# Two layers of a hybrid attention and expert trunk: second expert slots of 16 rows gathered and turned together, and one value product of 512 columns for four heads

## The chip, the cores and the metric

The program runs on one core of one Trainium2 chip (trn2). The metric is the device time of one execution in microseconds, as the median of several runs of the same program. The profile is one execution of its own, with the start and end of every instruction; its span runs from the first to the last instruction.

## The reference, cut to what matters

512 tokens of width 1024 go through two layers. Each layer adds a mixer with two attentions (A: chunks with relative positions; B: a window of two chunks, eight query heads on two key heads) and then a feed-forward part. In layer 1 that part is a sum over eight experts, of which each token uses two. Inputs and weights are float32.

```python
def swa_sink_alibi_attention(q, k, v, sinks):          # B: 8 query heads, 2 key/value heads
    ...
    alibi = -slopes[:, :, None, None] * jnp.abs(dist)[None, None]
    scores = jnp.where(valid, scores + alibi[None, None], NEG_INF)
    m = jnp.maximum(jnp.max(scores, axis=-1, keepdims=True), sink)
    e = jnp.exp(scores - m)
    probs = e / (jnp.sum(e, axis=-1, keepdims=True) + jnp.exp(sink - m))
    out = jnp.einsum('bnhgqk,bnkhd->bnqhgd', probs.astype(v.dtype), vb)
...
def moe_swiglu(h, w_router, w_gate, w_up, w_down):
    logits = (h @ w_router).astype(jnp.float32)
    top_v, top_i = lax.top_k(logits, TOP_K)
    top_w = jax.nn.softmax(top_v, axis=-1)
    combine = jnp.sum(jax.nn.one_hot(top_i, N_EXPERTS) * top_w[..., None], axis=-2)
    for e in range(N_EXPERTS):
        out = out + combine[..., e:e + 1] * swiglu(h, w_gate[e], w_up[e], w_down[e])
```

## The kernel before

**Products in two parts.** Every float32 operand is split into a high part, which ScalarE copies (`..._hi`), and the rest, which VectorE (in places POOL) subtracts (`..._lo`). A product is three matmuls: high by high, low by high, high by low. So each weight unit of up to 128 x 1024 numbers is loaded by SP, split by ScalarE and VectorE, and then used by TensorE. Each engine runs its instructions in the order in which they are written; semaphores join them.

**Attention.** 64 ticks per layer take one step each: a head `hh` and a block of 128 queries `qb` (`step`, L391). In tick t, TensorE transposes the probabilities of step t-2 (L2145), makes the scores of step t (L2157, L2158), then half of a gate projection (three 512-column matmuls, L1978, L1979, L1983), then half of the value products of the pair of steps (t-4)//2 (L2177, L2178), then the gate's other half. VectorE adds the bias and takes the maximum (L1490, L1498), scales the probabilities of the step before (L1509) and subtracts the low parts of the transposed ones; every fourth tick it drains a gate (L1407), and every fourth it sums a head (L1532). ScalarE takes exponentials (L1100) and the transposed high parts (L1089). POOL subtracts half of the gates' weights (L728), splits finished heads (`head_hi`, `head_lo`, L766, L774) and, for B, writes one distance tile per head (`distance_tile`, L756, L758), each once the bias buffer is free. B's value products go head by head: `pair_products` (L411) gives per head two products in the even pair (256 and 128 columns) and three in the odd pair (256, 128 and 128), each with high and low probabilities.

**Experts.** Tokens are put into lists of rows per expert: a first slot of `P` = 128 rows and a second slot of `TAIL` = 32, `CAP` = 160 together. An expert with more than 128 tokens takes the two-slot branch, one with more than `CAP` tokens makes the kernel run second rounds (`MORE_SEC` = 24 further two-slot sections). POOL gathers the rows from DRAM into `xg` (`gather`, L895, L900), for each expert and both slots; where a second slot is empty it gathers two rows of it. TensorE turns them by eight transposes for each slot (`turn_rows`, L2342, L2345), ScalarE and VectorE split them into `xt`. In a section, both turns for the next expert are made during the down units (after the fifth and the eighth).

A two-slot section computes gate and up with the weights standing and the tokens moving (`feature_products`, L2377). `xt` holds, side by side, the second slot's high part, the first slot's high part, its low part, and the second slot's low part, so that

```python
E.matmul(ps[:, bank + b, 0:2 * CAP], hi_of(u)[:, at:at + P], xt[:, k, P - TAIL:3 * P + TAIL], ...)
mm = E.matmul(ps[:, bank + b, 0:CAP], lo_part(u)[:, at:at + P], xt[:, k, P - TAIL:2 * P], ...)
```

are 320 and 160 columns (L2384, L2386). A one-slot section has the tokens standing and the weights moving, six matmuls of 512 columns per full unit. The rows go back to DRAM by POOL and are mixed at the end; SP keeps up to twelve units of weights loading ahead. The first section starts behind the router: POOL's two gathers for expert 0, their turns, the first units; SP's loads of units 7 to 11 wait for these gathers.

Of the kernel before, what the change touches and what calls it, by code (L numbers as in the profile page):

```python
# [51 lines left out]
PT_BLOCKS = 10  # L52
# [11 lines left out]
TAIL = 32  # L64
# [8 lines left out]
def build_kernel(nc, xT, g_mix, w_in, b_gate, rel_ext, sinks, w_a, w_b, w_out, g_ffn, w_gu, w_down, w_router,  # L73
                 moe_gu, moe_down, g_ffn_row, g_final_row, out):
    ctx = ExitStack()
    with ctx:
# [44 lines left out]

        v_both = sb("v_both", [P, TT, 2 * N_V, P], F32R, attn)
# [14 lines left out]
        t_top = sb("t_top", [P, 3, 2, HALF_T], F32R, attn)  # L137
# [9 lines left out]
        t_low = sb("t_low", [P, 9, 2, HALF_T], F32R, ffn)  # L147
# [3 lines left out]
        def t_split(t, k2):  # L151

            if t == 3:
                return [a_both[:, KF - 2 + part, k2, :].rearrange("p (b c) -> p b c", c=HALF_T) for part in range(2)]
            at = [4 * t + 2 * part + k2 for part in range(2)]
            return [t_low[:, i, :, :] if i < 9 else t_top[:, i - 9, :, :] for i in at]
# [40 lines left out]
        most = sb("most", [P, 1], I32, routed)  # L197
        routed.close()
# [15 lines left out]
        sb("expert_pad", [P, D - P], F32, expert)  # L214
# [7 lines left out]
        last_parts = ((flat(at_hi), flat(at_lo)), (flat(at_both), y_last_lo[:]))  # L222
        last_hit = row_hit[:].rearrange("p (s t) c -> p s t c", s=SLOTS)
# [40 lines left out]
        bias_in, bias_masked, bias_ready = sem("bias_in"), sem("bias_masked"), sem("bias_ready")  # L264
        k_doubled = sem("k_doubled")
# [23 lines left out]
        xt_turned, xt_hi_ready, xt_lo_ready = sem("xt_turned"), sem("xt_hi_ready"), sem("xt_lo_ready")  # L289
        m_silu_ready, m_act_ready = sem("m_silu_ready"), sem("m_act_ready")  # L290
# [10 lines left out]
        y_back = [sem(f"y_back{m}") for m in range(2 * TT)]  # L301
        mixed, mix_step, sq_ready, root_ready, inv_ready, scaled, act_out, dve_out = sem("mixed"), sem("mix_step"), sem("sq_ready"), sem("root_ready"), sem("inv_ready"), sem("scaled"), sem("act_out"), sem("dve_out")
# [66 lines left out]
        TURN_BANKS, FIRST_TURN_BANKS = (0, 2), (0, 4)  # L369
# [21 lines left out]
        def step(s):  # L391
            hh, qb = s // TT, s % TT
            if hh < HEADS:
                return dict(hh=hh, qb=qb, a=True, rows=HD * (hh % 2), v=hh, keys=(k_hi[:, hh, :], k_lo[:, hh, :]),
                            k0=0, nk=(qb + 1) * P)
            j, g = (hh - HEADS) // 2, hh % 2
            k0 = max(qb - 1, 0) * P
            return dict(hh=hh, qb=qb, a=False, rows=HD * g, v=HEADS + g, head=j + 4 * g, keys=(kb_hi[:, g, :], kb_lo[:, g, :]),
                        k0=k0, nk=(qb + 1) * P - k0)
# [3 lines left out]
        def own_blocks(s):  # L403

            st = step(s)
            nb, q = st["nk"] // P, s % 2
            if st["qb"] < 2:
                return slice(q, q + 7 * (nb - 1) + 1, 7)
            b = 2 + 2 * (st["k0"] // P - (0 if st["a"] else 1)) + q
            return slice(b, b + 2 * (nb - 1) + 1, 2)  # L410

        def pair_products(p):
# [3 lines left out]
            if step(2 * p)["a"]:  # L416
                return [(0, 2, 2, 2), (1, 4, 2, 2), (2, 6, 2, 2), (3, 9, 3, 1)]
            return [(2, 4, 2, 2), (1, 2, 2, 1), (3, 7, 3, 1)]
# [112 lines left out]
        GATES_AT = {4 * g: g for g in range(N_GATE)}  # L531

# [13 lines left out]
        def y_tiles(hh):  # L546

            return q_both[:, hh // 2 * 2, :], q_both[:, hh // 2 * 2 + 1, :]

# [4 lines left out]
        def _(sp):  # L554
# [131 lines left out]
        def _(pool):  # L686
# [46 lines left out]
            def bias_rows(i):  # L733

                if i % HEADS:
                    pool.wait_ge(bias_ready, i // HEADS * 2 * HEADS + i % HEADS)
# [12 lines left out]
            def distance_tile(layer, hh):  # L749

                H = layer * 2 * HEADS + hh
                head = step(TT * hh)["head"]
                if hh == HEADS:
                    pool.wait_ge(consts, 3)
                pool.wait_ge(nmax_ready, TT * (H - 1))
# [1809 lines left out]
```

## Time and profile before

| | |
|---|---|
| median of 3 runs | 1550.81 us (1550.41 to 1554.85) |
| span of the profiled execution | 1550.1 us, the time of that execution from first to last instruction |
| TensorE busy | 1529.5 us, 99% |
| VectorE, ScalarE, POOL busy | 71%, 56%, 22% |
| chain that ended last | 93% TensorE |
| DMA | 265.79 MB, 171 GB/s in the mean |

The shares are means over the whole span. For one stage, the busy time of its own stretch counts. Matmuls overlap: the printed length of one is longer than what it adds, so what it costs is read from the start of one to the start of the next.

### The profile page before, as it was taken

The page shows a single profiled execution, that of the slowest core. Times are in us where ns is not written, and L with a number is a line of the kernel's source. Part 1 is how long each engine was busy: PE and PEld are TensorE (multiplying, and loading weights), DVE is VectorE, ACT ScalarE, POOL GpSimd, SP SyncE. Part 2 cuts the span into 40 slices and gives each one's busy share as a digit, 9 for nine tenths or more (in the row PEclk, how much of TensorE's full clock was granted, in tenths as well). Part 3 has the DMA queues.
Part 4 walks back from the last instruction along what each step waited for, and adds up shares of the span by engine and source line. Part 5 has one row for each costly group of instructions (what it writes and reads, how often), then busy time and mean ns, then how long its engine had stood idle before and what let it go on. Part 6 is the DMA issues. An engine that isn't in the chain of part 4 may idle for free.

```text
span 1550.1 us, 24600 instructions
## 1 busy us (share of the span) xinstructions
PE 1529.5 (99%) x8392; PEld 1321.4 (85%) x8393; DVE 1099.5 (71%) x1784; ACT 872.2 (56%) x1418; POOL 333.7 (22%) x350
## 2 busy tenths in 40 slices
PE   8999999999999999999999999999999999999997
PEld 6888888888999988887888888879898888889895
DVE  7657765758989963436657766776676998887587
ACT  5436665335445442224347764565576888886564
POOL 0204564003544600002015662010000011110000
PEclk9999999999999999999999999999999999999999
DMA  6732212242453233336322112519777999997773
GB/s 221 205 99 69 64 66 82 83 149 84 161 182 131 89 123 91 98 105 153 108 78 80 59 63 88 190 65 327 254 254 256 364 383 373 391 376 267 239 257 132
DMA packets 89793, 265.79 MB, mean 171 GB/s; under 512 B 12497, under 2 KB 22737, under 8 KB 89680
## 3 DMA queue, kind: packets, MB, share of 16 engines
q1 hardware_dynamic: 82864, 248.59, 47.0%
q0 software_dynamic: 6816, 15.74, 3.5%
q8 instruction: 65, 1.06, 0.3%
q14 instruction: 48, 0.39, 0.1%
HBM read 242.84 MB, written 19.83 MB: 169 GB/s over the span
## 4 chain that ended last, share of the span: by engine, by line
PE 93%; DVE 3%; ACT 1%; DMA 1%; issue 1%; SPq 0%; DVEq 0%; ACTq 0%; POOLq 0%
PE ps L1978 14%; PE ps L1983 14%; PE ps L1979 14%; PE ps L2384 8%; PE ps L2359 5%; PE ps L2361 5%; PE ps L2360 5%; PE ps L2386 3%; PE ps L2264 2%; PE ps L2265 2%; PE ps L2272 2%; PE ps L2145 2%; PE ps L2233 2%; PE ps L2234 2%; PE ps L2238 2%; PE ps L2178 1%
## 5 line engine op out<-in xcount | busy, mean ns | idle before, releaser
L973 ACT ACTIVATE w_hi<-raw 128x1024 fp32r<-128x1024 f32 (+1 forms) x124 | 129.3, 1043 | 214.2 <-PE ps L1983 211.1
L1978 PE MATMUL ps<-h_hi,w_hi 128*128 128x512 f32 x544 | 219.9, 404 | 1.0 <-DVE h_lo L1395 0.6
L1979 PE MATMUL ps<-h_lo,w_hi 128*128 128x512 f32 x544 | 212.9, 391 | 0.0
L1983 PE MATMUL ps<-h_hi,w_lo 128*128 128x512 f32 x544 | 212.7, 391 | 0.0
L1375 DVE TENSOR_TENSOR m_lo<-m_raw,m_hi 128x1024 fp32r<-128x1024 f32 x144 | 167.9, 1191 | 58.8 <-ACT m_hi L1016 50.9
L1370 DVE TENSOR_TENSOR w_lo<-raw,w_hi 128x1024 fp32r<-128x1024 f32 (+1 forms) x94 | 112.9, 1201 | 101.6 <-ACT w_hi L973 96.7
L1016 ACT ACTIVATE m_hi<-m_raw 128x1024 fp32r<-128x1024 f32 x144 | 145.3, 1031 | 54.2 <-PE ps L2358 25.9
L2384 PE MATMUL ps<-xt,m_hi 128*128 128x320 f32 x592 | 154.3, 347 | 0.3 <-issue 0.3
L2386 PE MATMUL ps<-xt,m_lo 128*128 128x160 f32 x592 | 140.3, 237 | 0.0
L1983 PEld LDWEIGHTS ps<-h_hi,w_lo 128*128 128x128 f32 x544 | 102.1, 188 | 22.4
L1375 DVE TENSOR_TENSOR m_lo<-h_rows,m_hi 128x1024 fp32r<-128x1024 f32 (+1 forms) x96 | 102.0, 1087 | 22.1 <-ACT m_hi L1016 21.7
L1978 PEld LDWEIGHTS ps<-h_hi,w_hi 128*128 128x128 f32 x544 | 102.6, 189 | 14.4 <-DVE h_lo L1395 1.0
L1979 PEld LDWEIGHTS ps<-h_lo,w_hi 128*128 128x128 f32 x544 | 102.9, 189 | 12.7 <-issue 0.7
L2386 PEld LDWEIGHTS ps<-xt,m_lo 128*128 128x128 f32 x592 | 113.1, 191 | 0.1
L1016 ACT ACTIVATE m_hi<-h_rows 128x1024 fp32r<-128x1024 f32 (+1 forms) x96 | 90.1, 951 | 40.8 <-PE ps L2358 19.7
L2384 PEld LDWEIGHTS ps<-xt,m_hi 128*128 128x128 f32 x592 | 111.1, 188 | 0.9 <-issue 0.8
L900 POOL DMA_INDIRECT xg<-h_dram,lists x18 | 23.9, 1328 | 350.8 <-PE ps L2345 280.7
L728 POOL TENSOR_TENSOR w_lo<-raw,w_hi 128x512 fp32r<-128x512 f32 x64 | 82.7, 1293 | 55.6 <-DVE probs L1509 54.8
L1089 ACT ACTIVATE pT_hi<-ps 128x256 fp32r<-128x256 f32 (+3 forms) x128 | 50.7, 396 | 40.2 <-PE ps L2145 37.2
L1978 PE MATMUL ps<-a_both,w_hi 128*128 128x512 f32 x176 | 68.5, 389 | 0.0
L1979 PE MATMUL ps<-a_both,w_hi 128*128 128x512 f32 x176 | 68.5, 389 | 0.0
L1983 PE MATMUL ps<-a_both,w_lo 128*128 128x512 f32 x176 | 68.5, 389 | 0.0
(371 smaller groups left out, 4066.9 us busy)
## 6 DMA issues: line engine op xcount, KB each, us to landing
m_raw<-moe_g SPq DMA_DIRECT2D x88, 512.0 KB, 5.4
raw<-w_in SPq DMA_DIRECT2D x68, 512.0 KB, 3.3
m_raw<-moe_down SPq DMA_DIRECT2D x56, 512.0 KB, 5.7
raw<-w_gu SPq DMA_DIRECT2D x44, 512.0 KB, 3.9
h_rows<-moe_g SPq DMA_DIRECT2D x32, 512.0 KB, 5.1
h_rows<-moe_g SPq DMA_DIRECT2D x32, 384.0 KB, 4.7
h_rows<-moe_down SPq DMA_DIRECT2D x24, 512.0 KB, 5.6
m_raw<-moe_g SPq DMA_DIRECT2D x24, 384.0 KB, 5.4
```

The costliest lines, as they stand in the source:

```text
L728: ins = pool.tensor_tensor(lo, raw[:, n % RAW, c0:c1], hi.bitcast(F32), ALU.subtract)
L973: A.activation(split_of(n, 0, cols)[0], raw[:, n % RAW, 0:cols], ACT.Copy).then_inc(hi_ready, 1)
L1016: A.activation(hi_of(u)[:, 0:cols], raw_of(u)[:, 0:cols], ACT.Copy).then_inc(m_hi_ready, 1)
L1370: V.tensor_tensor(lo, raw[:, n % RAW, 0:cols], hi.bitcast(F32), ALU.subtract).then_inc(lo_ready, 1)
L1375: V.tensor_tensor(lo_part(u)[:, 0:cols], raw_of(u)[:, 0:cols], hi_of(u)[:, 0:cols].bitcast(F32), ALU.subtract).then_inc(m_lo_ready, 1)
L1978: E.matmul(ps[:, bank, :], wh, hi, start=first, stop=False)
L1979: E.matmul(ps[:, bank, :], wh, lo, start=False, stop=False)
L1983: return E.matmul(ps[:, bank, :], wl, hi, start=False, stop=final)
L2359: E.matmul(out, hi[:, x, :], wh, start=start, stop=False)
L2360: E.matmul(out, hi[:, x, :], wl, start=False, stop=False)
L2384: E.matmul(ps[:, bank + b, 0:2 * CAP], hi_of(u)[:, at:at + P], xt[:, k, P - TAIL:3 * P + TAIL], start=k == 0, stop=False)
L2386: mm = E.matmul(ps[:, bank + b, 0:CAP], lo_part(u)[:, at:at + P], xt[:, k, P - TAIL:2 * P], start=False, stop=k == KD - 1)
```

## The change

Second slots hold 16 rows instead of 32 (`CAP` = 144). The second slots of all eight experts, 128 rows, are gathered at once: SP copies the eight lists one below the other into `tail_list`, POOL gathers into `tail_rows`, TensorE turns them by eight transposes after the first section's second unit, ScalarE and VectorE split them into `tail_hi` and `tail_lo`. For each later section POOL copies the 16 columns of that expert into `xt` (`put_tails`). Expert 0's own second slot is still gathered and turned as before.

In B, the steps are reordered: a group `hh` is now one query block and the four heads of one key head, and the value product is made for the group, 512 columns per key tile, in the second of its pairs. `PT_BLOCKS` grows to 16 for it. The eight distance tiles of a layer are written ahead, over A's finished values.

```diff
-PT_BLOCKS = 10
+PT_BLOCKS = 16
-TAIL = 32
+TAIL = 16
...
+        tail_hi = entry_hit[:].rearrange("p j c i -> p (j c i)").rearrange("p (k c) -> p k c", c=EXPERTS * TAIL)
+        tail_rows = y_stage[:, 1, :]
...
-            j, g = (hh - HEADS) // 2, hh % 2
+            (qb, g), j = divmod(hh - HEADS, 2), s % TT
             k0 = max(qb - 1, 0) * P
...
+        def group_block(hh):
+            return {HEADS: 10, HEADS + 1: 0}.get(hh, 8 * (1 - hh % 2))
...
+        DISTANCES_AT = {3: (0,), 4: (1, 2), 5: (3, 4), 6: (5, 6, 7)}
... SP
+            sp.wait_ge(lists_ready, 1)
+            for e in range(EXPERTS):
+                sp.dma_start(tail_list[e * TAIL:(e + 1) * TAIL, :], lists[0:TAIL, SLOTS * e + 1, 0:1]).then_inc(tail_listed, 16)
             for sl in range(SLOTS):
                 sp.wait_ge(xg_in[sl], 16)
... POOL
-            def distance_tile(layer, hh):
+            def distance_tile(layer, head):
+                tile = distance_of(head)
...
+                if head % 4 == 0:
+                    pool.wait_ge(pv_done, layer * STEPS // 2 + 6 * (head // 4 + 1))
+                pool.tensor_scalar(tile[:, 0:2 * P], alibi[:], -2.0 ** -(head + 1), None, ALU.mult)
+                pool.tensor_copy(tile[:, 2 * P:2 * P + 1], sink[:, layer, head:head + 1]).then_inc(distance_ready, 1)
...
-                for sl in range(SLOTS):
+                for sl in range(SLOTS if p == 0 or p >= N_SEC else 1):
...
+            def put_tails(p):
+                mine = slice(p * TAIL, (p + 1) * TAIL)
+                if p == 1:
+                    pool.wait_ge(tail_lo_ready, TAILS_TURNED)
+                pool.tensor_copy(xt[:, :, x_part(0, 1)], tail_hi[:, :, mine])
+                pool.tensor_copy(xt[:, :, x_part(1, 1)], tail_lo[:, :, mine]).then_inc(tail_put, 1)
+                pool.wait_ge(tail_put, p)
             def next_rows(p, second_round):
-                for sl in range(SLOTS):
-                    pool.wait_ge(xg_in[sl], 16 * (p + 2))
-                pool.wait_ge(xt_turned, 4 * (p + 2))
+                pool.wait_ge(xg_in[0], 16 * (p + 2))
+                pool.wait_ge(xt_turned, 2 * (p + 2))
+                if p + 1 < N_SEC:
+                    put_tails(p + 1)
...
             gather(0)
+            pool.wait_ge(tail_listed, 16 * EXPERTS)
+            pool.indirect_dma_start(out=tail_rows, out_offset=None, in_=h_dram,
+                                    in_offset=bass.IndirectOffsetOnAxis(ap=tail_list[:, 0:1], axis=0)).then_inc(tails_in, 16)
... ScalarE (VectorE likewise, with tail_lo)
             turned_x(0, 1, FIRST_TURN_BANKS)
+            for hb in range(2):
+                A.wait_ge(tail_turned, 2 + hb + 1)
+                A.activation(tail_hi[:, 4 * hb:4 * hb + 4, :], ps[:, TAIL_BANK + hb, :].rearrange("p (k c) -> p k c", c=P),
+                             ACT.Copy).then_inc(tail_hi_ready, 1)
...
-                    if u in TURN_X and not last:
-                        turned_x(i * 4 + 4 * (first + 1), TURN_X.index(u))
+                    if u == TURN_X[0] and not last:
+                        turned_x(i * 2 + 2 * (first + 1), 0)
+                    if u == TURN_X[1] and first == N_SEC:
+                        turned_x(i * 2 + (TAILS_TURNED + 2), 1)
... TensorE
+                        if hh >= HEADS and pair % 2:
+                            qb = step(2 * pair)["qb"]
+                            tiles = [kt for kt in (qb - 1, qb) if kt >= 0]
+                            if half == 0:
+                                E.wait_ge(pT_lo_ready, 2 * p + 2)
+                                E.wait_ge(y_added, layer * 2 * HEADS + hh - 1)
+                            if half < len(tiles):
+                                b = group_block(hh) + TT * half
+                                out, last_tile = ps[:, O_BANK + hh % 2, :], half == len(tiles) - 1
+                                p_hi, p_lo = (part[:, b:b + TT, :].rearrange("p b c -> p (b c)") for part in (pT_hi, pT_lo))
+                                E.matmul(out, v_both[:, tiles[half], v, :], p_hi, start=half == 0, stop=False)
+                                mm = E.matmul(out, v_both[:, tiles[half], v, :], p_lo, start=False, stop=last_tile)
+                                if last_tile:
+                                    mm.then_inc(pv_done, 2)
...
+            def turn_tails():
+                E.wait_ge(tails_in, 16)
+                for k in range(KD):
+                    tr = E.transpose(ps[:, TAIL_BANK + k // 4, (k % 4) * P:(k % 4 + 1) * P], tail_rows[:, k * P:(k + 1) * P], ident[:])
+                    if k % 4 == 3:
+                        tr.then_inc(tail_turned, 1)
... TensorE, in one_pass
-                elif slots == 1:
-                    E.wait_ge(xt_lo_ready, i * 4 + (4 * first + 2))
                 else:
-                    E.wait_ge(xt_lo_ready, i * 4 + (4 * first + 4))
+                    E.wait_ge(xt_lo_ready, i * 2 + (2 * first + 2))
+                    if first == N_SEC:
+                        E.wait_ge(tail_lo_ready, i * 2 + (TAILS_TURNED + 2))
+                    elif slots > 1:
+                        E.wait_ge(tail_put, i + first)
...
                             E.wait_ge(y_copied, i * SLOTS + (SLOTS * first + SLOTS))
+                            if opening:
+                                E.wait_ge(tail_lo_ready, TAILS_TURNED)
...
+                        if opening and slots > 1 and u == 1:
+                            turn_tails()
...
-                        if u in TURN_X and turn_next:
+                        if turn_next and u in (TURN_X if first == N_SEC else TURN_X[:1]):
```

## Rows read from the trace of the kernel before

**Rows 1.** The page's first part: busy us (share of the span) x instructions, by engine.
```profile
PE 1529.5 (99%) x8392; PEld 1321.4 (85%) x8393; DVE 1099.5 (71%) x1784; ACT 872.2 (56%) x1418; POOL 333.7 (22%) x350
```

**Rows 2.** Busy us by stretch: PE, PEld, DVE, ACT, POOL; clock, DMA share, GB/s.
```profile
200.00:240.00 40.00, 40.00 (x236) 34.14 (x235) 26.96 (x105) 27.63 (x72) 26.17 (x30) 1.00 0.21 67
1055.00:1095.00 40.00, 40.00 (x312) 40.00 (x311) 29.07 (x32) 26.09 (x39) 0.00 (x0) 1.00 0.90 320
1240.00:1280.00 40.00, 40.00 (x197) 34.62 (x195) 36.38 (x38) 34.38 (x42) 5.31 (x4) 1.00 1.00 384
```

**Rows 3.** TensorE in order of time, first and 79th pair of a two-slot section.
```profile
1064.78 0.35 PE L2384 MATMUL ps<-xt,m_hi 128*128 128x320 f32 x1
...
1084.93 0.35 PE L2384 MATMUL ps<-xt,m_hi 128*128 128x320 f32 x1
```

**Rows 4.** Groups by line and shape: the 320-column matmuls (busy us, mean ns | idle before).
```profile
L2384 PE MATMUL ps<-xt,m_hi 128*128 128x320 f32 x592 | 154.3, 347 | 0.3 <-issue 0.3
...
L2384 PE MATMUL ps<-xt,m_hi_last 128*128 128x320 f32 x112 | 30.3, 347 | 0.0
```

**Rows 5.** TensorE in order of time: six steps of 256, ten of 512 columns.
```profile
458.81 0.29 PE L2264 MATMUL ps<-h_hi,w_hi 128*128 128x256 f32 x1
...
459.54 0.28 PE L2264 MATMUL ps<-h_hi,w_hi 128*128 128x256 f32 x1
...
460.49 0.39 PE L2234 MATMUL ps<-h_lo,w_hi 128*128 128x512 f32 x1
...
462.77 0.39 PE L2234 MATMUL ps<-h_lo,w_hi 128*128 128x512 f32 x1
```

**Rows 6.** TensorE in attention's second half: half ticks from L1979 to L1979.
```profile
221.82 0.40 PE L1979 MATMUL ps<-h_lo,w_hi 128*128 128x512 f32 x1
...
222.28 0.22 PE L2177 MATMUL ps<-pT_hi,v_both 128*128 128x128 f32 x1
...
222.74 0.39 PE L1979 MATMUL ps<-h_lo,w_hi 128*128 128x512 f32 x1
...
223.78 0.39 PE L1979 MATMUL ps<-h_lo,w_hi 128*128 128x512 f32 x1
...
224.23 0.28 PE L2177 MATMUL ps<-pT_hi,v_both 128*128 128x256 f32 x1
...
224.70 0.40 PE L1979 MATMUL ps<-h_lo,w_hi 128*128 128x512 f32 x1
...
225.85 0.40 PE L1979 MATMUL ps<-h_lo,w_hi 128*128 128x512 f32 x1
...
226.99 0.39 PE L1979 MATMUL ps<-h_lo,w_hi 128*128 128x512 f32 x1
```

**Rows 7.** TensorE in a one-slot section: a second slot's turn between down products.
```profile
1384.02 0.39 PE L2361 MATMUL ps<-m_hi,at_lo 128*128 128x512 f32 x1
1384.25 1.03 PE L2345 MATMUL ps<-ident,xg 128*128 128x128 f32 x8
...
1385.35 0.40 PE L2360 MATMUL ps<-m_lo,at_hi 128*128 128x512 f32 x1
```

**Rows 8.** POOL in order of time: the first gathers of expert 0 and 1.
```profile
1043.09 1.05 POOL L900 DMA_INDIRECT xg<-h_dram,lists  x1 [6.58 <-DMA h_dram<-h_rows]
...
1051.11 0.94 POOL L900 DMA_INDIRECT xg<-h_dram,lists  x1 [5.77 <-PE ps L2345]
```

**Rows 9.** TensorE in order of time: the first matmul of the first section's third unit.
```profile
1055.22 0.35 PE L2384 MATMUL ps<-xt,m_hi 128*128 128x320 f32 x1
```

**Rows 10.** SP's issues in order of time: the loads behind the first gathers.
```profile
1048.12 1.76 SPq L573 DMA_DIRECT2D h_rows<-moe_g  x4
```

**Rows 11.** DMA queues from 1043 to 1048 us: packets, MB, share (the gathers' queue).
```profile
q0 software_dynamic: 192, 0.66, 40.8%
```

**Rows 12.** The same from 1055 to 1061 us.
```profile
q0 software_dynamic: 192, 0.66, 29.3%
```

**Rows 13.** DMA issues: a small copy, KB each, us to landing.
```profile
h_dram<-zeros POOLq DMA_DIRECT2D x1, 4.0 KB, 1.7
```

More of the change, by code:

```diff
@@ L548, in y_tiles, with y_places, y_summed @@
             return q_both[:, hh // 2 * 2, :], q_both[:, hh // 2 * 2 + 1, :]
+        def y_places(hh):
+            st = step(TT * hh)
+            rows = slice(st["rows"], st["rows"] + HD)
+            if st["a"]:
+                return [of[rows, :] for of in y_tiles(hh)]
+            mine = slice(st["qb"] * P, (st["qb"] + 1) * P)
+            return [q_both[rows, HEADS + part:2 * HEADS:2, mine] for part in range(2)]
+        def y_summed(hh):
+            st = step(TT * hh)
+            whole = y_sum[st["rows"]:st["rows"] + HD, :]
+            return whole if st["a"] else whole.rearrange("p (j c) -> p j c", c=P)
         block = ctx.enter_context(nc.Block())
@@ L826, in _ @@
                         bias_mask(layer * HEADS + hh + 4)
-                    elif hh + 4 < 2 * HEADS:
-                        distance_tile(layer, hh + 4)
+                    for head in DISTANCES_AT.get(hh, ()):
+                        distance_tile(layer, head)
                     if hh >= 0:
@@ L1825, in _ @@
             hit_ins.then_inc(last_rows_ready, 1)
+            for hb in range(2):
+                V.wait_ge(tail_hi_ready, 2 + hb + 1)
+                mine = slice(4 * hb, 4 * hb + 4)
+                lo_of(tail_lo[:, mine, :], ps[:, TAIL_BANK + hb, :].rearrange("p (k c) -> p k c", c=P),
+                      tail_hi[:, mine, :]).then_inc(tail_lo_ready, 1)
             def mix(t, c, base):
-                V.wait_ge(y_back[2 * t + c], 16 * (base + 1))
+                V.wait_ge(y_back[2 * t + c], X_TILE + 16 * (base + 1))
                 if c:
@@ L1871, in section @@
                             lo_of(lo, full, hi).then_inc(at_lo_ready, SLOTS // slots)
-                    if u in TURN_X and not last:
-                        turned_x(i * 4 + 4 * (first + 1), TURN_X.index(u))
+                    if u == TURN_X[0] and not last:
+                        turned_x(i * 2 + 2 * (first + 1), 0)
+                    if u == TURN_X[1] and first == N_SEC:
+                        turned_x(i * 2 + (TAILS_TURNED + 2), 1)
                 if last:
@@ L2167, in _ @@
                         v = step(2 * pair)["v"]
-                        products = pair_products(pair)
-                        if half == 0:
+                        products = pair_products(pair) if hh < HEADS else []
+                        if hh >= HEADS and pair % 2:
[12 more added lines that the diff above has]
+                                    mm.then_inc(pv_done, 2)
+                        if hh < HEADS and half == 0:
                             E.wait_ge(pT_lo_ready, 2 * p + 2)
@@ L2410, in one_pass @@
                         continue
-                    if u == 1 and slots == 1:
-                        E.wait_ge(xt_lo_ready, i * 4 + (4 * first + 4))
                     E.wait_ge(m_lo_ready, i * M_UNITS + (first * M_UNITS + u + 1))
```

147 lines of the change are left out of this document (82 added, 65 removed).

## The prediction, made before the change was run

> **What bounds the kernel now.** I read the page first, then the busy time by stretches, then the order of TensorE's instructions in each stage that the change touches. The page puts TensorE at 99% of the span [rows 1]. The stretches say that this is no average over unlike stages: in the second half of attention (200 to 240 us), in an expert with two slots (1055 to 1095) and in experts with one (1240 to 1280), TensorE is busy 40.00 of 40 us at a granted clock of 1.00, while VectorE and ScalarE stay at or under 91% and 86% [rows 2]. So a nanosecond taken from TensorE's stream is a nanosecond of the end, until something else stops it. What could: in the one-slot stretch the DMA engines are busy for all of it at 384 GB/s [rows 2], and the attention hands every score tile round three engines.
>
> A busy TensorE is still not one price per column. Where 256-column matmuls follow each other they start 0.73/6 = 0.122 us apart; 512-column ones 2.28/10 = 0.228 us apart [rows 5]. That is a slope of 0.106/256 = 0.415 ns per column. In attention a half tick is three 512-column gate matmuls (0.684 us by the same rows) and what lies between them. With two value matmuls of 128 columns it takes 0.92 us, with two of 256 columns also 0.92 us, with four of 128 columns 1.14 us [rows 6]. So a matmul of 128 columns costs the 0.11 to 0.12 us that one of 256 costs: there is a least time per matmul, and below about 256 columns narrowing gives nothing.
>
> **1. Sixteen instead of 32 columns for the second slot.** In a two-slot expert, each weight block makes one matmul of 320 columns and one of 160. Seventy-eight such pairs take 1084.93 - 1064.78 = 20.15 us, 0.258 us each [rows 3]; there are 592 + 112 = 704 of them, four experts of 176 [rows 4]. By the slope a 320-column matmul takes 0.122 + 64 x 0.000415 = 0.148 us, which leaves 0.110 us to the 160-column one: it sits on the least time. After the change the widths are 288 and 144. The first loses 32 x 0.415 = 13.3 ns, the second nothing, and 704 x 13.3 ns = **9.4 us**. The bounds: if the narrow one shrinks along the slope as well, 16 x 0.415 = 6.6 ns more, 14.1 us; if the pair is held by something that is not columns, 0. I take 9.4, since three rows put the least time at 0.11 us or above.
>
> The Trainium skill (TensorE: Matmul & The Clock Gate, section Back-to-back issue gap) gives a lone matmul a gap of its columns over 2.4 GHz plus some 2.5 ns, without a least time of that size. By it the pair would lose 48/2.4 = 20 ns, 14.1 us in all, and the whole sum would be 25.0 us instead of 20.3. The trace speaks against it for narrow matmuls (0.92 us with 128 and with 256 columns [rows 6]).
>
> The down products, the copies out of PSUM and the placing of the last expert keep their counts; VectorE's and ScalarE's tiles in these sections get a tenth shorter, off the path.
>
> **2. One turn of all second slots.** Before, each of the seven section changes turns the next expert's second slot with eight transposes, used or not. One such turn, set between 512-column matmuls, takes 1385.35 - 1384.02 = 1.33 us from one of them to the next but one, where 0.46 is theirs: 0.87 us [rows 7]. Seven go, one (all 128 rows at once, in the first section) is added: 6 x 0.87 = **5.3 us**. With them go, per section, two ScalarE and two VectorE splits and a POOL gather; in their place POOL copies two tiles of 128 elements per partition. TensorE waits for these copies only in a two-slot section and only at its start; they are queued behind the turn of the first slot at the fifth down unit, so at least seven units of six 0.228 us matmuls, 9 us, hide them. POOL's output moves are queued behind the copies; they start after the section's end anyway. If that cover failed, the cost would be the copies themselves, under 1 us for each of three sections.
>
> In the one-slot sections the same weights must now arrive in a section 0.87 us shorter, with the DMA engines already busy throughout. I cost this at nothing: TensorE shows no idle time there although loads, gathered rows and sent rows all run in the same stretch. The bound is those turns given back in the four sections, 3.5 us.
>
> **3. The tail list and the long gather in the opening.** SP gets eight copies of 16 words, POOL one gather of 128 rows, TensorE's third unit waits behind the turn. SP is free then: its next step, the loads of rows 10, waits for the first gathers anyway. Eight issues at about 0.44 us [rows 10] follow the lists, which are there before POOL's first gather at 1043.09 [rows 8]; a small copy lands 1.7 us after its issue [rows 13]. Estimate: the list is whole near 1046.5. The opening's two gathers, issued from 1043.09 on, have moved all their 192 packets before 1048 [rows 8, 11], so 4.9 us is enough for such a gather: the tails are in near 1051.4. TensorE wants them before its third unit, at 1055.22 [rows 9]. Cover 3.8 us, so I cost the wait at **0**. Behind the turn ScalarE and VectorE split it and only then go on with weight unit 6; units 2 to 5 (eight pairs each, 8 us) are split by then and cover that.
>
> The upper bound comes from the next gather. Issued at 1051.11, under the weight loads, its packets all fall between 1055 and 1061 [rows 8, 12], 10 us. Should the tail gather miss the time before SP's loads at 1048.12 [rows 10], it could land near 1058 to 1061: up to 5.8 us late.
>
> **4. Value products of 512 columns.** Per head, before, the four value half ticks hold 2 x 256, 2 x 128, 2 x 256 and 4 x 128 columns: 3 x (0.92 - 0.684) + (1.14 - 0.684) = 1.16 us [rows 5, 6]. After, a group is four heads at one query block. A group with two key tiles has four 512-column matmuls, 4 x 0.228 = 0.91 us; one with one tile has two, 0.46. Per layer eight heads cost 9.3 us, and six full and two short groups 6.4 us. Two layers: **5.8 us** less; with a half tick's base of 0.69 instead of 0.684 it is 5.4, so I take 5.6. Scores, transposes, exponentials and splits keep their number and width, only their order changes. The distance tiles move to POOL's fourth to seventh head steps (up to three at once); POOL is busy 26 of 40 us there before [rows 2], and a late tile stops only the first score of one head. The lower bound is 0: the products now all fall in two of every four ticks, so the other two get shorter, and it is in these that VectorE also drains the gates and sums a head. If VectorE or ScalarE can't follow the short ticks, the old pace stays.
>
> **Sum.** 9.4 + 5.3 + 5.6 = 20.3 us off TensorE's stream. The profiled execution spans 1550.1 us, with some 0.3 to 0.7 us around it against the two lower runs; the median shown is 1550.81. Forecast: 1550.8 - 20.3 = **1530.5 us**.
>
> **Rivals.** (a) *Every column pays*, the narrow matmul too: 4.7 us more, 1525.8. For it: the slope holds from 512 to 256. Against: 128 costs what 256 costs [rows 6]. (b) *The pair doesn't shrink*, its 0.258 us being set by two weight loads and not by columns: 9.4 less, 1539.9. Against: the second of the pair is already at 0.110, so the first is at 0.148, well over it. (c) *The tail gather is caught under the weight loads* in the opening: up to 5.8 us of waiting, 1536.3. For it: the next gather's 10 us [rows 8, 12]. The Trainium skill (DMA: Bandwidth & Descriptors, section Queues, rings and completion order) says that a DMA engine takes turns between its queues packet by packet. By that rule a gather under load would share the engines from its start; the trace differs, as no packet of that gather moves before 1055 [rows 12]. (d) *Attention keeps its pace*, the short ticks being bound by VectorE and ScalarE: 5.6 less, 1536.1. For it: 27 of 40 us on each, in uneven ticks; against: a third of their time is free [rows 2] and nothing there stops TensorE now. (e) *Slower: an expert overflows.* A first and second slot now hold 128 + 16 = 144 tokens instead of 160. From 145 tokens on any expert, the kernel enters its second rounds, 24 more two-slot sections with at least 176 x 0.245 = 43 us of pairs each: over 1000 us more. The reference's router, worked out on its own inputs, gives the experts 131, 132, 113, 119, 120, 126, 142 and 141 tokens, which is also why four sections use two slots. The margin is two tokens.
>
> **How the numbers follow.** The forecast gets 0.70, (a) 0.07, (b) 0.05, (c) 0.09, (d) 0.07, (e) 0.02. A range from 1525.5 to 1537 takes in the forecast with 3.5 us of one-slot turns lost, (a), (c) and (d); it leaves out (b), (e) and two losses together. A change of 0.3%, 4.7 us, is about what a measurement here can tell from none. All cases but (e) are faster by more; for several losses together I keep 0.03 each for no change and for slower.
>
> **What the profile after would show.** Step 1: pairs of 288 and 144 columns, 0.245 us apart, 704 of them; 0.238 would mean (a), 0.258 (b). Step 2: 80 transposes of gathered rows where there were 128, and TensorE still busy without a gap in the one-slot stretches; a gap there, behind a split that waited for a load, means the weights. Step 3: no idle time of TensorE ahead of the long turn behind the second unit; if there is one that a DMA ends, it is (c). Step 4: 56 value matmuls of 512 columns per hi and lo together in the two layers' second halves, and no idle time ahead of the probability transposes; idle time that VectorE's probabilities end is (d). Wrong altogether would be this reasoning if TensorE's busy share fell while its instructions shrank as told.

## The result, and the profile after

The changed kernel takes 1541.02 us (median of 4 runs, 1539.64 to 1542.74), the kernel before 1551.67 on the same chip: ratio 0.9931, interval 0.9917 to 0.9944. It is 10.7 us faster where 20.3 were forecast, and above the range. The profiled execution spans 1537.9 us.

The page's busy line of the changed kernel and, under it, the busy us of stretches (PE, PEld, DVE, ACT, POOL; clock, DMA share, GB/s); the first three stretches answer to [rows 1, 2]:

```profile
PE 1515.3 (99%) x8240; PEld 1303.2 (85%) x8241; DVE 1099.8 (72%) x1772; ACT 865.2 (56%) x1406; POOL 333.0 (22%) x358
```

```profile
200.00:240.00 40.00, 40.00 (x214) 33.29 (x213) 29.36 (x108) 28.78 (x75) 22.54 (x21) 1.00 0.19 66
1055.00:1095.00 40.00, 39.25 (x305) 39.09 (x305) 28.49 (x33) 27.03 (x42) 0.00 (x0) 0.96 0.79 277
1240.00:1280.00 40.00, 40.00 (x199) 34.58 (x198) 37.20 (x38) 34.93 (x42) 2.50 (x3) 1.00 1.01 392
1049.70:1052.80 3.10, 0.01 (x1) 0.00 (x0) 0.00 (x0) 0.00 (x0) 0.00 (x0) 0.82 0.99 365
1052.80:1058.30 5.50, 5.38 (x25) 5.39 (x25) 1.38 (x2) 1.19 (x2) 0.00 (x0) 0.50 1.03 419
```

TensorE is still at 99%, but no longer full everywhere: in the two-slot stretch it has 39.25 of 40 us at a clock of 0.96. The missing 0.75 us are a stop ahead of weight unit 6, shown below; the clock comes from the last stretch, 5.5 us at 0.50, its lower level of 1.2 GHz; and just ahead of both lie 3.1 us in which it does nothing.

TensorE in order of time (start, length, line, tiles, in brackets the idle time ahead and what ended it): a value product, the wait for the tail rows, two pairs behind it, the stop ahead of unit 6, the first two and the 79th pair [rows 3] of an undisturbed stretch, and two turns of first slots in one-slot sections.

```profile
223.76 0.40 PE L2249 MATMUL ps<-pT_hi,v_both 128*128 128x512 f32 x1
223.99 0.39 PE L2250 MATMUL ps<-pT_lo,v_both 128*128 128x512 f32 x1
...
1052.91 1.97 PE L2436 MATMUL ps<-ident,y_stage 128*128 128x128 f32 x8 [3.21 <-DMA y_stage<-h_dram,tail_list]
...
1057.31 0.54 PE L2475 MATMUL ps<-xt,m_hi 128*128 128x288 f32 x1
...
1057.77 0.54 PE L2475 MATMUL ps<-xt,m_hi 128*128 128x288 f32 x1
...
1065.17 0.40 PE L2475 MATMUL ps<-xt,m_hi 128*128 128x288 f32 x1 [0.75 <-DVE m_lo L1437]
...
1074.36 0.34 PE L2475 MATMUL ps<-xt,m_hi 128*128 128x288 f32 x1
1074.53 0.23 PE L2477 MATMUL ps<-xt,m_lo 128*128 128x144 f32 x1
1074.60 0.34 PE L2475 MATMUL ps<-xt,m_hi 128*128 128x288 f32 x1
...
1093.59 0.34 PE L2475 MATMUL ps<-xt,m_hi 128*128 128x288 f32 x1
...
1278.20 0.38 PE L2429 MATMUL ps<-ident,xg 128*128 128x128 f32 x2
...
1325.55 0.49 PE L2429 MATMUL ps<-ident,xg 128*128 128x128 f32 x3
```

Seventy-eight pairs take 19.23 us, 0.2465 us each (0.258 before). Two sections' turns lie 47.35 us apart (48.24 between the same turns before). Behind the wait a pair takes 1057.77 - 1057.31 = 0.46 us. What led to the wait is in the order of SP's issues and of POOL's, and ScalarE shows what followed:

```profile
1036.39 5.04 SPq L674 DMA_DIRECT2D tail_list<-lists  x8
1042.71 1.76 SPq L609 DMA_DIRECT2D h_rows<-moe_g  x4
```

```profile
1037.51 1.03 POOL L935 DMA_INDIRECT xg<-h_dram,lists  x1 [5.54 <-DMA h_dram<-h_rows]
...
1043.44 0.94 POOL L983 DMA_INDIRECT y_stage<-h_dram,tail_list  x1 [3.73 <-PE ps L2429]
```

```profile
1061.41 1.28 ACT L1329 ACT_TABLE_LOAD   x1 [5.89 <-issue]
1062.71 0.20 ACT L1329 ACTIVATE warm<-eps 128x1 f32<-128x1 f32 x1
1062.82 1.04 ACT L1069 ACTIVATE m_hi<-m_raw 128x1024 fp32r<-128x1024 f32 x1
```

The eight list copies take 0.63 us each, and the last one has landed at 1043.18. The tail gather follows at 1043.44. (Its bracket names TensorE, but in the kernel the list is all that it waits for, and in each of six kernels it starts 0.26 us after the list has landed.) SP has begun its weight loads at 1042.71, so the gather goes out 0.7 us behind them. And in the groups of DMA issues (KB each, us to landing) it needs 9.4 us:

```profile
y_stage<-h_dram,tail_list POOLq DMA_INDIRECT x1, 9.4
```

TensorE is through unit 1 at 1049.7 and waits until 1052.9. ScalarE then copies the tails and stands 5.9 us at the door of its loop ("issue": it waits for nothing that the profile shows), so that weight unit 6 is split late and TensorE stops again, 0.75 us.

**Where the 10 us are.** Attention, by its first and last probability transposes: 137.50 and 137.57 us per layer instead of 139.34 and 139.32, so 3.6 us of 5.6. First to last pair of the first section: 50.97 us instead of 45.24, where the later two-slot section, undisturbed, went from 45.17 to 43.11. The last two-slot section has a gap of 0.55 us ahead of its unit 6 and takes 43.88 us instead of 43.11. There VectorE is late: ScalarE has split unit 6 at 1459.92 (1458.88 + 1.04), VectorE begins on it at 1462.45.

```profile
1458.88 1.04 ACT L1069 ACTIVATE m_hi<-m_raw 128x1024 fp32r<-128x1024 f32 x1
```

```profile
1462.45 1.22 DVE L1437 TENSOR_TENSOR m_lo<-m_raw,m_hi 128x1024 fp32r<-128x1024 f32 x1 [5.77 <-ACT m_hi L1069]
```

### The profile page after: what moved, and what is told of

It is laid out like the page before. It is cut to its first block, busy times and chain, and to the rows that moved or that the text cites. A ratio compares the mean times of both kernels' runs of the same rounds, so it can differ in the third digit from the quotient of the medians.

```text
span 1537.9 us, 24159 instructions
## 1 busy us (share of the span) xinstructions
PE 1515.3 (99%) x8240; PEld 1303.2 (85%) x8241; DVE 1099.8 (72%) x1772; ACT 865.2 (56%) x1406; POOL 333.0 (22%) x358
## 4 chain that ended last, share of the span: by engine, by line
PE 91%; DVE 3%; DMA 2%; issue 1%; ACT 1%; DVEq 0%; SPq 0%; ACTq 0%; POOLq 0%
PE ps L2048 14%; PE ps L2049 14%; PE ps L2053 14%; PE ps L2475 7%; PE ps L2450 5%; PE ps L2452 5%; PE ps L2451 5%; PE ps L2477 3%; PE ps L2348 2%; PE ps L2356 2%; PE ps L2349 2%; PE ps L2215 2%; PE ps L2318 2%; PE ps L2317 2%; PE ps L2322 2%
## 5 line engine op out<-in xcount | busy, mean ns | idle before, releaser
L1069 ACT ACTIVATE m_hi<-m_raw 128x1024 fp32r<-128x1024 f32 x144 | 145.0, 1030 | 44.3 <-PE ps L2449 24.5
L2475 PE MATMUL ps<-xt,m_hi 128*128 128x288 f32 x592 | 149.5, 345 | 1.7 <-DVE m_lo L1437 1.3
L2477 PE MATMUL ps<-xt,m_lo 128*128 128x144 f32 x592 | 136.8, 231 | 0.0
L952 POOL CAST xt<-entry_hit 128x128 fp32r<-128x128 f32 x7 | 4.9, 705 | 287.7 <-PE ps L2429 287.7
```

The costliest lines, as they stand in the source:

```text
L1069: A.activation(hi_of(u)[:, 0:cols], raw_of(u)[:, 0:cols], ACT.Copy).then_inc(m_hi_ready, 1)
```

## The experiments

Of each run the first section's length from first to last wide matmul is given; it was 45.24 us before. The column "before" is the kernel before, measured beside that run on the same chip. An interval reaches some 2 us to each side, and the times of the changed kernel and of the runs come from several chips: against its own "before", a run's gain over the changed kernel is 0.6 to 1.5 us smaller than the plain difference that the text gives. So the arguments rest on stretches of the traces, which repeat closely (the undisturbed two-slot section takes 43.11 us in every kernel with the new widths).

| kernel | us | before | ratio (interval) | first section, us |
|---|---|---|---|---|
| the changed kernel | 1541.02 | 1551.67 | 0.9931 (0.9917 to 0.9944) | 50.97 |
| 1 experts_alone | 1541.45 | 1550.42 | 0.9943 (0.9929 to 0.9956) | 49.08 |
| 2 attention_alone | 1546.31 | 1550.42 | 0.9975 (0.9963 to 0.9986) | 45.25 |
| 3 loads_later | 1536.51 | 1550.42 | 0.9911 (0.9897 to 0.9924) | 47.97 |
| 4 tiles_on_scalar | 1537.25 | 1550.42 | 0.9913 (0.9900 to 0.9927) | 50.73 |
| 5 warm_wait | 1540.62 | 1551.05 | 0.9929 (0.9915 to 0.9942) | 52.88 |
| 6 hi_on_vector | 1538.72 | 1551.05 | 0.9922 (0.9908 to 0.9935) | 49.09 |
| 7 later_vector | 1533.16 | 1551.05 | 0.9888 (0.9873 to 0.9903) | 44.02 |
| 8 all_three | 1530.97 | 1551.05 | 0.9877 (0.9862 to 0.9892) | 44.02 |
| 9 experts_later | 1537.53 | 1550.18 | 0.9923 (0.9909 to 0.9937) | 44.03 |
| 10 lists_by_two | 1542.42 | 1550.18 | 0.9951 (0.9937 to 0.9965) | 48.23 |

**1 and 2. Each half alone.** Run 1 is the kernel before with the parts of the diff in SP, the experts and the tails; run 2 has the attention parts and the distance tiles.

> The kernel before with only the expert half of the change (tails of 16 rows, one tail gather for all experts), attention as before. Theory A (the expert half lost about half of its forecast in its opening, the attention half about a third of its own): experts give 6.5 to 8.5 us of the 14.7 that were forecast, so 1543 to 1545 us, with the 3 us wait for the tail rows and the half clock behind it in the trace. Rival B (the two halves disturb each other, for instance through the layout of the code or the memory): alone, the expert half gives its 14.7, so about 1537 us, without the long wait.

> The kernel before with only the attention half of the change. Theory A: 3.5 to 4 us less than before, 1547.5 to 1548.5 us, three multiplies of VectorE per layer that last 0.85 to 1.25 us instead of 0.2 to 0.45, and two gaps of 0.2 us of TensorE per layer ahead of the probability transposes. Rival B: 5.6 us less, 1546 us, no such gaps.

The halves gave 9.0 and 4.1 us, each a little more than theory A said, and run 2's time is nearer to that of rival B. The traces decide for theory A in both: run 1 has the wait for the tail rows (3.27 us) and seven pairs at the lower clock behind it, run 2 the long multiplies (0.86 to 1.28 us, three per layer) and the gaps behind them. Together the halves gave 2.4 us less than the two alone, which the intervals of the times can't tell from nothing. But in the traces run 1's first section is 1.9 us shorter than the changed kernel's. Part of this, the stop ahead of unit 6, needs both halves, as runs 6 and 9 show.

Run 2 has the first part of it already. Nothing holds ScalarE at tails there, and still it stands 6.80 us at the door of its loop (then the queue of that stretch, 1045 to 1051.2 us; an instruction packet carries code):

```profile
1052.05 1.28 ACT L1292 ACT_TABLE_LOAD   x1 [6.80 <-issue]
```

```profile
q14 instruction: 2, 0.02, 0.6%
```

It costs nothing in run 2, whose first section takes 45.25 us as before: ScalarE comes to the door at 1045.25 and is through early enough for unit 6.

**3. The loads held until the tail rows are in** (the changed kernel, SP):

```diff
+            sp.wait_ge(tails_in, 16)
             for u in range(M_EARLY, M_RAW):
```

> The changed kernel, SyncE holding its weight loads of the first expert until the tail rows are in. Theory A (the tail gather is late because it goes out behind the loads): it is issued at the same time as before, 1043.4, lands 4 to 5 us later at 1048 instead of 9.4 us later, before TensorE wants it at 1049.5; the 3.2 us wait and the half clock go, ScalarE's entry into the section is no longer held; 5 to 7 us less than the changed kernel, 1534 to 1536 us. Rival B (the gather of 128 rows takes 9 us by itself): lands at 1052.9 all the same, no gain, and the later loads cost up to 3 us more. Rival C: the gather is early, but the loads, now 5 us later, are waited for by the splits at units 7 to 12: gain of 2 to 4 us only.

The gather, by its tile (us from issue to landing), without loads beside it:

```profile
L984 POOL DMA_INDIRECT y_stage<-h_dram,tail_list x1: 947/947/947, 1043.4 to 1043.4; - x1
...
DMA to landing us min/median/max: 4.3/4.3/4.3
```

Same issue time, 4.3 us instead of 9.4: rival B falls, the loads were the cause. TensorE turns the tails at 1049.53 without a wait. But the gain is 4.5 us, not 5 to 7, since a wait appeared that theory A had ruled out:

```profile
1060.57 0.40 PE L2476 MATMUL ps<-xt,m_hi 128*128 128x288 f32 x1 [2.17 <-DVE m_lo L1438]
```

```profile
1056.81 1.28 ACT L1330 ACT_TABLE_LOAD   x1 [5.56 <-issue]
```

It is not rival C: the held loads are those of units 7 to 11, and unit 6 was loaded ahead of them. ScalarE again stands at the door of its loop, 5.56 us, and splits unit 6 only then. In this time the DMA engines carry code beside the loads (queues from 1050.7 to 1056: packets, MB, share):

```profile
q1 hardware_dynamic: 553, 2.02, 97.3%
q14 instruction: 2, 0.02, 0.8%
```

**4. The distance tiles on ScalarE** (the changed kernel; POOL's `distance_tile` goes, ScalarE has the same two operations, one tile every other tick):

```diff
-        DISTANCES_AT = {3: (0,), 4: (1, 2), 5: (3, 4), 6: (5, 6, 7)}
+        DISTANCES_AT = {17: 0, 19: 1, 21: 2, 23: 3, 29: 4, 31: 5, 33: 6, 35: 7}
...
+                A.activation(tile[:, 0:2 * P], alibi[:], ACT.Copy, scale=-2.0 ** -(head + 1))
+                A.activation(tile[:, 2 * P:2 * P + 1], sink[:, layer, head:head + 1], ACT.Copy).then_inc(distance_ready, 1)
...
+                    if tick in DISTANCES_AT:
+                        distance_tile(layer, DISTANCES_AT[tick])
```

> The changed kernel with the eight distance tiles of a layer made by ScalarE, one every other tick, instead of GpSimd. Theory A (GpSimd's tiles push its splits of the value sums onto VectorE's multiplies, which then last until GpSimd is done): no multiply over 0.62 us in attention, no gap of TensorE ahead of the probability transposes, 1.5 to 2 us less than the changed kernel over two layers, about 1539 us. Rival B (the gaps come from VectorE's shorter ticks in the second half, not from GpSimd): the gaps stay, within 0.5 us of the changed kernel. Rival C: ScalarE becomes late instead, new gaps ahead of the transposes, 1 to 3 us more.

What it is about, first in the changed kernel: VectorE and POOL in order of time, and the transpose that waited.

```profile
168.54 1.20 DVE L1571 TENSOR_SCALAR probs<-probs,stat 128x128 f32<-128x128 f32 x1
169.66 0.68 DVE L1441 TENSOR_TENSOR pT_lo<-ps,pT_hi 128x512 fp32r<-128x512 f32 x1
```

```profile
167.26 0.88 POOL L795 TENSOR_SCALAR distances<-alibi 128x256 f32<-128x256 f32 x1
168.10 0.18 POOL L796 COPY distances<-sink 128x1 f32<-128x1 f32 x1
168.37 1.28 POOL L810 TENSOR_TENSOR q_both<-y_sum,q_both 64x512 fp32r<-64x512 f32 x1
```

```profile
169.79 0.33 PE L2215 MATMUL ps<-ident,probs 128*128 128x128 f32 x1 [0.24 <-DVE probs L1571]
```

A multiply of 128 columns lasts 1.20 us: it begins 0.17 us after POOL's split of a head has begun and ends 0.09 us after that split has ended. The distance tile of 1.1 us ahead had pushed that split there. The multiplies of both layers, changed kernel first, then this one (ns min/median/max):

```profile
L1571 DVE TENSOR_SCALAR probs<-probs,stat x128: 285/354/1251, 113.7 to 933.1; 128x256 f32<-128x256 f32 x64, 128x128 f32<-128x128 f32 x32, 128x384 f32<-128x384 f32 x16, 128x512 f32<-128x512 f32 x16
```

```profile
L1568 DVE TENSOR_SCALAR probs<-probs,stat x128: 285/354/490, 114.7 to 932.0; 128x256 f32<-128x256 f32 x64, 128x128 f32<-128x128 f32 x32, 128x384 f32<-128x384 f32 x16, 128x512 f32<-128x512 f32 x16
```

None over 0.49 us is left, and no gap. Attention takes 136.42 and 136.54 us, 2.1 us less than in the changed kernel, as expected; rivals B and C fall. The whole gave 3.8 us; 0.8 of the rest is the gap in the last section, which is not there in this run, the remainder is within the spread of the changed kernel's times.

**5. TensorE kept busy in the wait** (the changed kernel):

```diff
                         if opening and slots > 1 and u == 1:
+                            keep_warm(13)
                             turn_tails()
```

> The changed kernel with 13 multiplications of an idle tile (3.0 us by the row of the same 13 ahead) between unit 1 and the turn of the tails, so that TensorE does not stand still while the tail rows are late. Theory A (the half clock behind the wait costs 1.75 us in 8 pairs and 0.75 us in the transposes, but ScalarE enters its loop's code only at 1061.4 whatever TensorE does, held by a code fetch behind the weight loads): the clock stays at 1.0, the pairs take 0.245 us throughout, and the idle of 0.75 us ahead of unit 6 grows to 2.5 to 3.5 us; gain 0 to 0.8 us. Rival B (the clock is a cost of its own): 2.5 us less than the changed kernel, 1538.5 us.

```profile
1050.60:1054.20 3.60, 3.13 (x16) 1.32 (x16) 0.00 (x0) 0.00 (x0) 0.00 (x0) 1.00 1.01 373
1065.10:1071.50 6.40, 6.40 (x28) 6.40 (x29) 5.78 (x6) 5.52 (x8) 0.00 (x0) 0.50 0.70 225
```

```profile
1065.10 0.61 PE L2475 MATMUL ps<-xt,m_hi 128*128 128x288 f32 x1 [2.06 <-DVE m_lo L1437]
```

The stretches are those of the idle matmuls and of the pairs behind unit 6's wait. The clock stayed at 1.00 through the wait for the tails, and the idle time moved to unit 6, 2.06 us, somewhat short of the expected 2.5 to 3.5. The gain of 0.4 us is less than the spread of either kernel; in the profiled execution, the slowest of five, the first section is even 1.9 us longer (52.88 us). Half of theory A was wrong: the clock fell after this second idle time instead, for 14 pairs. The 2.5 us of rival B did not come, but as the clock fell all the same, this run doesn't price the clock by itself. What it shows is that, while ScalarE is late, what is saved ahead of unit 6 is waited for there.

**6 and 7. VectorE copies the tails**, so that ScalarE goes into its loop at once; 6 on the changed kernel, 7 with the held loads of run 3.

```diff
-                A.activation(tail_hi[:, 4 * hb:4 * hb + 4, :], ps[:, TAIL_BANK + hb, :].rearrange("p (k c) -> p k c", c=P), ACT.Copy).then_inc(tail_hi_ready, 1)
+                V.tensor_copy(tail_hi[:, mine, :], ps[:, TAIL_BANK + hb, :].rearrange("p (k c) -> p k c", c=P)).then_inc(tail_hi_ready, 1)
```

> The changed kernel with the two copies of the turned tail rows made by VectorE, so that ScalarE goes on into its loop at 1045 instead of 1055.5. Theory A (ScalarE's late entry costs the idle of 0.75 us ahead of unit 6 and nothing else while the tail gather is late): the 3.2 us wait and the half clock stay, ScalarE's idle of 5.9 us marked issue at the entry is 2 us or less, 0.7 to 1.2 us less than the changed kernel, about 1540 us. Rival B: no change, the entry is as late as before because the code fetch is slow wherever it stands.

> Both repairs of the opening at once: SyncE's loads held until the tail rows are in, and VectorE making the two copies of the tails. Theory A: neither the wait for the tail rows (3.2 us) nor that for the split of unit 6 (2.17 us with the later loads alone) is left, the clock stays at 1.0 in the opening, 3.5 to 4.5 us less than with the later loads alone: 1532 to 1533 us. Rival B (ScalarE's entry is slow by itself): the 2.17 us wait stays, 1536 us.

In run 6, ScalarE's stand at the loop is no shorter:

```profile
1052.46 1.28 ACT L1325 ACT_TABLE_LOAD   x1 [6.33 <-issue]
```

so theory A's 2 us was wrong. But it now falls into TensorE's wait for the tails and the stop at unit 6 is gone; 2.3 us, more than expected. The first section is 1.9 us shorter: 0.9 us in the step to unit 6, and 1.0 us because the clock fell only behind the turn of the tails, at 1055.3, where in the changed kernel it had fallen at 1051.7, during the wait (the eight transposes took 1.09 us instead of 1.97). Run 1 has the same 1.09 us; no run shows what moved that fall, and the turn lies ahead of ScalarE's stand, so this part isn't shown to come from it. With both repairs (run 7) the section takes 44.02 us without a stop and at full clock, and the whole 3.35 us less than run 3. The stand itself is 4.3 us even there, most of it ahead of the loads, so rival B was right that it is slow by itself and wrong that it costs.

**9. The held loads on the expert half alone** (run 1 with the line of run 3). It asks why ScalarE is late.

> The kernel before with the expert half of the change alone, and SyncE holding its weight loads until the tail rows are in. Theory A (ScalarE's late entry comes with the code of both halves together: with the expert half alone its 8 KB of code were fetched at 1037, ahead of the loads, and it entered within 1 us): no 2.17 us wait ahead of unit 6, the first section's pairs span 44.0 us instead of 49.1, so 5 us less than the expert half alone, 1536 to 1537 us, which is the whole of the 14.7 us forecast for the experts. Rival B (ScalarE's entry is late in any kernel whose tails it copies): the 2 us wait and the half clock behind it appear here too, 1539 to 1540 us.

```profile
1056.59 1.28 ACT L1307 ACT_TABLE_LOAD   x1 [0.76 <-issue]
```

No stop at unit 6, first section 44.03 us, 5.05 less than run 1. So ScalarE's stand does not come from copying tails. Nor does it take the code of both halves, as theory A said: run 2 stands 6.80 us with the attention half alone. It is 4.2 to 6.8 us in every kernel that has the attention half, 0.8 us in the two that have the expert half alone, and 1.1 us before. Here two code packets of queue 14 came between 1030 and 1045, ahead of the jump, and none between 1050 and 1057, while in the changed kernel two came between 1055.1 and 1060.6, during it (queue of that stretch):

```profile
q14 instruction: 2, 0.02, 0.8%
```

The stop at unit 6 thus takes two things: the attention half, with which ScalarE stands at the door, and the tails, which bring it there 10 us later than in run 2 (1055.52 in the changed kernel, 1045.25 there). Run 9's 1537.53 us give 12.7 of the 14.7 us; the last two-slot section has a gap of 1.36 us in this run.

**10. The list copies shared** by SP and ScalarE (the changed kernel, four each).

```diff
-            for e in range(EXPERTS):
+            for e in range(0, EXPERTS, 2):
... ScalarE, ahead of its last row copies
+            for e in range(1, EXPERTS, 2):
+                A.dma_start(tail_list[e * TAIL:(e + 1) * TAIL, :], lists[0:TAIL, SLOTS * e + 1, 0:1]).then_inc(tail_listed, 16)
```

> The changed kernel with four of the eight copies of the tail list issued by ScalarE, four by SyncE. Theory A (it only matters that the gather is out before the loads): the list is whole at about 1041 instead of 1043.3, the gather goes out 1.5 us or more before SyncE's first load at 1042.7, lands within 6 us, by 1047.5, and TensorE does not wait for the tail rows; what is left is the late entry of ScalarE, as with the later loads: 4 to 5 us less than the changed kernel, 1536 to 1537 us. Rival B (a gather under way is overtaken by loads issued after it, too): it lands after 1049.5, TensorE waits 1 to 3 us, gain of 0 to 2.5 us.

A miss, for a reason that neither theory had: ScalarE's four issues take 2.79 us ahead of copies that TensorE waits for.

```profile
1041.34 0.90 PE L2078 MATMUL ps<-ident,xs 128*128 128x128 f32 x3 [3.36 <-ACT x_rows L1064]
```

TensorE's first pair comes 13.6 us after POOL's first gather instead of 8.1. The tail gather goes out at 1043.45, level with the loads at 1043.50, and lands 7.6 us later. As TensorE is later too, it doesn't wait for the tails; at unit 6 it stops for 2.43 us, behind a stand of ScalarE of 5.83 us. Since the gather didn't get ahead of the loads, rival B stays open. For the dispute this gives a third point: the gather takes 4.3 us without loads, 7.6 with loads from the same moment, 9.4 with loads 0.7 us ahead.

**8. All three**: held loads, tails copied by VectorE, tiles on ScalarE.

> The two repairs of the opening, and the distance tiles on ScalarE. If the three costs are separate, the sum of what they gave alone: 1551.0 of the kernel before, less 20 to 22, so 1529 to 1531 us, the time that was forecast for the change. If the repairs disturb each other: above 1533 us.

1530.97 us, 20.1 less than before and 0.5 from the forecast for the change. That it comes so near is in part luck: its trace gives 19.3 us in the stretches of the three terms, and 1.6 us in stretches that no term touches. The busy us of three stretches:

```profile
200.00:240.00 40.00, 40.00 (x214) 33.28 (x213) 29.26 (x108) 28.72 (x75) 22.42 (x20) 1.00 0.19 66
1040.00:1080.00 40.00, 39.66 (x318) 38.50 (x317) 28.90 (x46) 23.69 (x36) 1.90 (x2) 1.00 0.89 338
1240.00:1280.00 40.00, 40.00 (x198) 34.58 (x198) 37.52 (x41) 32.71 (x39) 2.25 (x3) 1.00 1.01 390
```

## Why the prediction was wrong

**Step 1, the pair: right in size, its reason not shown.** Three of four pairs took 0.244 us, every fourth 0.254, so the mean went from 0.2582 to 0.2465 us: 704 x 11.7 ns = 8.2 us, not 9.4. Rivals (a) and (b) fell. But the step split the pair into 0.148 us for the wide matmul and 0.110, a least time, for the narrow one, and let only the wide one shrink. In the trace before, the narrow one starts 0.19 us behind the wide one (1064.78, [rows 3]), and the next wide one 0.07 us behind that:

```profile
1064.97 0.24 PE L2386 MATMUL ps<-xt,m_lo 128*128 128x160 f32 x1
1065.04 0.35 PE L2384 MATMUL ps<-xt,m_hi 128*128 128x320 f32 x1
```

After the change both distances are shorter, by 6 ns each in the mean of 78 pairs (0.185 to 0.180 and 0.073 to 0.067 us). Which matmul pays for what can't be read from overlapping ones, and 0.110 us stands nowhere in them.

**Step 2, the turns: right.** 48.24 - 47.35 = 0.89 us a section, six times 5.3 us, and no loss to the weights in the one-slot stretches. (The step's own 6 x 0.87 is 5.2, not 5.3.)

**Step 3, the opening: failed.** The step said that the list is whole near 1046.5, that 4.9 us is enough for the gather, "so I cost the wait at **0**". Counted from POOL's first gather, the list was to be whole after 3.4 us; it took 5.7. Eight issues took 0.63 us each instead of 0.44 (1.5 us of the 2.3), the rest was a later start and landing. That alone would have eaten 2.3 of the 3.8 us of cover. But SP's loads are released by the first gathers, 5.2 us after POOL's first issue, and the tail gather came at 5.9: it crossed from one side of the loads to the other, and 4.3 us became 9.4. Rival (c) had named this with a chance of 0.09 and a price of up to 5.8; the wait and the lower clock behind it cost 5.1 us (49.08 or 49.09 against 44.03 and 44.02).

The same step said of weight unit 6 that "units 2 to 5 (eight pairs each, 8 us) are split by then and cover that". This failed too, and no rival had it: ScalarE, held at the tails until 1055.52, then stood 5.9 us at its loop, and TensorE's step to unit 6 took 0.9 us more. Another 1.0 us of the first section went to the clock, which in the changed kernel had fallen before the turn of the tails and in runs 1 and 6 only behind it.

**Step 4, the products: right in size, given back in part.** Attention without the collisions takes 136.45 and 136.59 us, 5.6 us less than before, as forecast. The step said "only their order changes" and put the moved tiles at no cost, since POOL has free time. Free time was not the question: POOL's work, moved by a microsecond, fell onto VectorE's multiplies and held them. That cost 2.0 us. It was not rival (d): with the tiles away, the short ticks kept up. The forecast's sign of (d), "idle time that VectorE's probabilities end", is in the trace all the same (169.79, 0.24 us), so the sign could not tell a slow VectorE from one that is held.

**The sum.** 8.2 + 5.3 + 5.6 = 19.1 us were there to win. The wait with its clock took 5.1, the step to unit 6 and the earlier fall of the clock 1.9, the collisions 2.0 and the gap in the last section 0.8, 9.8 together; that leaves 9.3, where 10.7 were measured. The two profiles lie 12.2 us apart, and they put the rest into stretches that no step touches: 1.2 us ahead of the first attention (the first loads land earlier), 1.0 between the second attention and POOL's first gather, 0.7 behind the last pair. The gap in the last section comes with VectorE's entry into that section. In the five kernels of the new widths that have a gap, its next instruction comes 4.6 to 5.9 us after its jump (5.1 in the changed kernel), in the five without, 3.7 or 3.8 us. ScalarE's stand there does not decide it (3.35 us in the changed kernel, 4.89 in run 3, which has no gap). What makes VectorE's entry longer or shorter stays open.

## What to carry to other kernels

A new transfer with a cover of a few microseconds is safe only if it is also ahead of the next large loads at that cover's worst case: ask which side of them it falls on, not only how long it takes. When work moves to an engine that is half idle, look at what stands at that minute on the engine beside it, and price a wait on TensorE with the slower clock that follows it. And a stand of an engine at the door of a loop can cost nothing as long as it comes there early: ScalarE's was hidden with the attention half alone and stopped TensorE once the expert half brought ScalarE there later.

## What the runs showed of the hardware

- VectorE's multiply (from SBUF to SBUF) waits for a whole POOL instruction: six times 0.85 to 1.25 us where the others of the changed kernel take 0.29 to 0.56, each ending 0.08 or 0.09 us after POOL's. The Trainium skill (SBUF — State Buffer, section SBUF: two separate sides) says that the port pair of the two is an exclusive lock for certain VectorE instructions (those in a two-port mode, or with two SBUF inputs against a GpSimd one that reads SBUF), held for the whole instruction, by which the later one blocks fully. The trace agrees for the multiply; the forecast should have weighed this rule.
- ScalarE's entry into a loop took 0.8 us in the two kernels with the expert half alone and 4.2 to 6.8 us in all with the attention half; one or two 8 KB code packets arrive during each of the long ones, none during the short ones. The Trainium skill (Runtime: NRT & Kernel Launch, section Instruction fetch mechanics) says that a taken branch to code that isn't loaded stops the engine until the code is fetched; these runs agree. That the code's place decided it is argued from when the packets came, and no run moved the code alone.
- After idle times of 3.2 to 3.3 us, or 2.1 to 2.4, TensorE ran at its lower level, with pairs at 0.453 instead of 0.245 us, for 7 to 15 pairs.
